# Six tiles' out-projection and router moved between the attention units; both maps' scores side by side; two fixed expert slots

**Trace summary.** The page is one execution under the profiler, slowest core; times in us unless marked ns, Lnnn a source line. Parts: engine busy times, 40 slices in busy tenths (PEclk is TensorE's granted clock), DMA queues, the critical chain, the costliest instruction groups (busy, mean ns, idle before and its releaser), DMA issues.

```text
span 930.0 us, 16391 instructions
## 1 busy us (share of the span) xinstructions
PE 814.1 (88%) x6283; PEld 509.2 (55%) x6283; DVE 565.2 (61%) x922; ACT 442.7 (48%) x856; POOL 258.0 (28%) x172
## 2 busy tenths in 40 slices
PE   3999988888999999967899999995289999999885
PEld 2766643354646644324566755552277787676641
DVE  6743569765454613168688734435685677788848
ACT  5432120568562312136567624433435757767723
POOL 2113986521332000020000000000334573443204
PEclk9999999979999999988899999997579999999988
DMA  8415886401033368853000015332697879999864
GB/s 305 99 49 174 247 271 196 156 0 46 1 97 92 123 209 264 259 191 114 0 2 1 1 68 182 136 115 90 207 327 239 285 244 303 297 317 341 236 206 183
DMA packets 98883, 155.08 MB, mean 167 GB/s; under 512 B 13671, under 2 KB 63399, under 8 KB 98802
## 3 DMA queue, kind: packets, MB, share of 16 engines
q1 hardware_dynamic: 91266, 132.97, 43.2%
q0 software_dynamic: 5920, 17.32, 7.4%
q10 hardware_dynamic: 1616, 3.70, 1.1%
HBM read 129.30 MB, written 27.81 MB: 169 GB/s over the span
## 4 chain that ended last, share of the span: by engine, by line
PE 56%; DVE 16%; ACT 9%; issue 6%; DMA 6%; SPq 3%; POOL 3%; DVEq 0%; ACTq 0%; POOLq 0%
PE ps L2239 14%; PE ps L2240 13%; PE ps L2241 13%; PE ps L2578 2%; POOL kv L891 2%; DVE mxs L1827 2%; DMA w_reg<-in_w_up 2%; ACT w_reg L1153 1%; PE ps L2458 1%; DVE w_reg L1499 1%; DMA gt<-q_scratch 1%; PE ps L2566 1%; PE ps L2663 1%; DVE gbc L1552 1%; ACT hT_reg L1361 1%
## 5 line engine op out<-in xcount | busy, mean ns | idle before, releaser
L891 POOL TENSOR_TENSOR kv<-kv,gt 128x1024 f32<-128x1024 f32 x32 | 80.6, 2543 | 49.7 <-DMA kv<-in_cache_k 49.7
L2239 PE MATMUL ps<-hT_reg,w_reg 128*128 128x344 f16 x288 | 89.6, 311 | 2.7 <-DVE hT_reg L1511 2.7
L961 POOL DMA_INDIRECT sum_scratch<-kv,dest x24 | 67.9, 2828 | 83.0 <-DMA sum_scratch<-kv,dest 75.1
L2241 PE MATMUL ps<-hT_reg,w_reg 128*128 128x344 f16 x288 | 89.6, 311 | 0.0
L919 POOL TENSOR_TENSOR rst<-rst,neghalf 128x1 f32<-128x1 f32 (+3 forms) x27 | 23.7, 879 | 237.4 <-DVE rst L1808 237.4
L2240 PE MATMUL ps<-hT_reg,w_reg 128*128 128x344 f16 x288 | 89.5, 311 | 0.0
L2239 PE MATMUL ps<-w_reg,hT_reg 128*128 128x512 f16 x192 | 73.0, 380 | 1.9 <-ACT kv L1142 1.9
L2240 PE MATMUL ps<-w_reg,hT_reg 128*128 128x512 f16 x192 | 72.8, 379 | 0.0
L2241 PE MATMUL ps<-w_reg,hT_reg 128*128 128x512 f16 x192 | 72.8, 379 | 0.0
L1265 ACT ACTIVATE hT_reg<-ps,mxn 128x128 f32<-128x128 f32 (+7 forms) x64 | 47.1, 739 | 50.8 <-DVE mxn L1828 45.3
L2239 PE MATMUL ps<-hT_reg,dg_reg 128*128 128x128 f16 (+4 forms) x256 | 54.7, 237 | 2.0 <-DVE hT_reg L2067 2.0
(11 more groups left out here) (422 smaller groups left out, 2128.7 us busy)
## 6 DMA issues: line engine op xcount, KB each, us to landing
kv<-in_cache_k SPq DMA_DIRECT2D x64, 256.0 KB, 3.3
w_reg<-in_w_gate SPq DMA_DIRECT2D x16, 1024.0 KB
w_reg<-in_w_up SPq DMA_DIRECT2D x16, 1024.0 KB
w_reg<-in_w_down SPq DMA_DIRECT2D x16, 1024.0 KB
w_reg<-in_w_in SPq DMA_DIRECT2D x12, 1024.0 KB, 7.2
mix_reg<-in_cache_v SPq DMA_DIRECT2D x32, 256.0 KB, 3.0
kv<-in_cache_v SPq DMA_DIRECT2D x32, 256.0 KB, 3.0
mix_reg<-in_x_prompt SPq DMA_DIRECT2D x8, 512.0 KB, 8.5
```

The lines of the kernel that those rows point to most:

```text
L891: pool.tensor_tensor(pg, pg, qbc[:, b % 2].unsqueeze(1).to_broadcast([P, 2, 512]), ALU.mult).then_inc(s_kq, 1)
L961: pool.indirect_dma_start(out=sumd[:, :], out_offset=bass.IndirectOffsetOnAxis(ap=dest[0:r, 2 * e + g:2 * e + g + 1], axis=0), in_=yb[0:r, ...
L2239: pe.matmul(out, lh, rh, start=start, stop=False)
L2241: return pe.matmul(out, ll, rh, start=False, stop=stop)
```

**Old kernel.**

| what | value |
|---|---|
| time, median of 3 runs | 932.97 us (928.83 to 937.24) |
| the profiled execution's own time / its span | 931.81 us / 930.0 us |
| busy over the span | TensorE 88%, VectorE 61%, ScalarE 48%, GpSimd 28% |
| TensorE busy in 400 to 440 us | 28.29 of 40 us, granted clock 0.83 |
| TensorE busy in 440 to 480 us | 35.91 of 40 us, granted clock 0.91 |
| TensorE busy in 480 to 520 us (units of tiles 5 to 7) | 39.75 of 40 us |
| TensorE busy in 560 to 600 us (out-projections) | 40.00 of 40 us |
| TensorE busy in 640 to 680 us (router's decisions) | 13.66 of 40 us, granted clock 0.53 |
| 760 to 800 us (experts) | TensorE 39.28 of 40 us, DMA engines 0.93 busy |
| 800 to 860 us (experts) | TensorE 57.25 of 60 us, DMA engines 1.02 busy |

**Task.**

```python
def diff_attend(q, k, v, lam, q_pos, k_pos):
    q1, q2 = jnp.split(q, 2, axis=-1)
    k1, k2 = jnp.split(k, 2, axis=-1)
    mask = k_pos[None, :] <= q_pos[:, None]
    def probs(qa, ka):
        s = jnp.einsum('bqhd,bkhd->bhqk', qa, ka).astype(jnp.float32) * scale
        return jax.nn.softmax(jnp.where(mask, s, -jnp.inf), axis=-1)
    w = probs(q1, k1) - lam * probs(q2, k2)
    return jnp.einsum('bhqk,bkhv->bqhv', w.astype(v.dtype), v)
...
    diff_o = rmsnorm(diff_o, diff_g) * (1.0 - lam_init)
    mix = jnp.concatenate([gla_o.reshape(B, L, GLA_V), diff_o.reshape(B, L, DIFF_V)], axis=-1)
    x = x + mix @ w_out
    x = x + hier_moe(rmsnorm(x, norm2), w_rg, b_rg, w_re, b_re, w_gate, w_up, w_down)
```

**Change tried.** The out-projection, residual add, norm, transposes of h and router product of tiles 0 to 5 (EARLY = 6) are spread over the attention units from u = 11 on, a quarter of a tile's product per unit. The product gets bank 5 for itself. The transposes of the attention weights, those of h and the router's product share bank 4; each waits until the earlier contents have been read. The tiles' h lies in regions that are free during attention, so expert 0's first weights are asked for after the last early transpose. In the units from 16 on, the scores of the two maps alternate matmul by matmul, as they did in the shorter ones, and wait for both exponentials of the unit before. The splits of the third and fourth piece of w_out move from units 2 and 6 to units 6 and 9. The sample tokens' norm moves into unit 21 and after it. The fixed expert slots become two instead of three, so the capacities change from 208, 208, 208, 212, 200, ... to 208, 208, 212, 200, ... with one more slot of 128 at the end.

```diff
-FIXED = 3
+FIXED = 2
...
-DEC_AT = 4
+EARLY = 6
+DEC_AT = 21
...
+        xb = kv[:, 0].rearrange("p (s d) -> p s d", s=2)
+        h2e = kv[:, 1, 0:1024]
+        h2Te = kv[:, 1, 1024:2048].bitcast(F16).rearrange("p (l k t) -> p l k t", l=2, k=KC)
+        h2se = w_reg[:, 0:2048].bitcast(F16).rearrange("p (s d) -> p s d", s=2)
...
-        WO_AT = (2, 6)
+        WO_AT = (6, 9)
...
-            sp.wait_ge(s_wol, KC // 2)
-            load_gate_up(0)
+            sp.wait_ge(s_dcm, 1)
+            for t in range(2):
+                sp.dma_start(xb[:, t], x_p[t]).then_inc(s_xr[t], 16)
+            for t in range(EARLY):
+                sp.wait_ge(s_x1, 2 * (t + 1))
+                sp.dma_start(sumd[t * P:t * P + P], xb[:, t % 2]).then_inc(s_x1o, 16)
+                if t + 2 < EARLY:
+                    sp.wait_ge(s_h2, t + 1)
+                    sp.wait_ge(s_x1o, 16 * (t + 1))
+                    sp.dma_start(xb[:, t % 2], x_p[t + 2]).then_inc(s_xr[t % 2], 16)
+                sp.wait_ge(s_h2h, t + 1)
+                sp.wait_ge(s_h2l, t + 1)
+                sp.dma_start(h2d[1 + t * P:1 + t * P + P], h2se[:, t % 2]).then_inc(s_h2o[t % 2], 16)
             sp.wait_ge(s_wTe, FILL0[UN])
             sp.wait_ge(s_pv, UN)
-            for t in range(-2, NT + 1):
+            for t in range(EARLY, EARLY + 2):
+                sp.dma_start(xr[:, t % 2], x_p[t]).then_inc(s_xr[t % 2], 16)
+            for i in range(2):
+                sp.wait_ge(s_h2o[i], 16 * (EARLY // 2))
+            sp.wait_ge(s_h2T, 2 * EARLY)
+            load_gate_up(0)
...
                 if e + 3 < NE:
                     sp.wait_ge(s_mlo, 2 * e + 4)
-                    if e + 3 == FIXED:
-                        sp.wait_ge(s_re, 4)
                     load_gate_up(e + 3)
...
             load_gate_up(1)
             sp.wait_ge(s_mlo, 2)
             sp.wait_ge(s_gx[0], y_sent(0))
+            sp.wait_ge(s_re, 4)
             load_gate_up(2)
             load_down(1)
...
-                        act.activation(wT[:, v % 2, 4 * f:4 * f + w], ps[:, 4 + (FILL0[v] + f) % 2, 0:P * w].rearrange(
+                        act.activation(wT[:, v % 2, 4 * f:4 * f + w], ps[:, 4, 0:P * w].rearrange(
                             "p (j q) -> p j q", j=w), ACT.Copy).then_inc(s_wTe, 1)
+                if u % H == 3 and 0 <= (u - 19) // H < EARLY:
+                    t = (u - 19) // H
+                    for lo in range(2):
+                        act.wait_ge(s_h2T, 2 * t + lo + 1)
+                        if t and lo == 0:
+                            act.wait_ge(s_rt, t)
+                        act.activation(h2Te[:, lo], bank16(4).rearrange("p (k t) -> p k t", k=KC),
+                                       ACT.Copy).then_inc(s_hTh, 1)
...
+                if u % H == 3 and 0 <= (u - 15) // H < EARLY:
+                    t = (u - 15) // H
+                    x1_square(t, xb[:, t % 2])
+                if u % H == 1 and 0 <= (u - 17) // H < EARLY:
+                    t = (u - 17) // H
                     act.wait_ge(s_h2, t + 1)
+                    if t == 0:
+                        act.wait_ge(s_wol, KC // 2)
                     if t >= 2:
                         act.wait_ge(s_h2o[t % 2], 16 * (t // 2))
-                        act.wait_ge(s_h2T, t - 1)
-                    act.activation(h2s[0:r, t % 2, 0:D], h2[0:r, t % 2], ACT.Copy).then_inc(s_h2h, 1)
-                if t == DEC_AT:
+                        act.wait_ge(s_h2T, 2 * (t - 1))
+                    act.activation(h2se[:, t % 2, 0:D], h2e, ACT.Copy).then_inc(s_h2h, 1)
...
+            def add_early(t, half):
+
+                cs = slice(512 * half, 512 * half + 512)
+                dve.wait_ge(s_xr[t % 2], 16 * (t // 2 + 1))
+                dve.wait_ge(s_om, 2 * t + half + 1)
+                dve.scalar_tensor_tensor(xb[:, t % 2, cs], ps[:, 5, :], ISC2, xb[:, t % 2, cs], ALU.mult,
+                                         ALU.add).then_inc(s_x1, 1)
+
+            def logits(v, bank):
+                r = rows(v)
+                dve.wait_ge(s_rt, v + 1)
+                dve.scalar_tensor_tensor(lg[0:r, v], ps[0:r, bank, 0:NG + NE], ISC2, br[0:r], ALU.mult,
+                                         ALU.add).then_inc(s_rtr, 1)
...
+                if u % H == 1 and 0 <= (u - 13) // H < EARLY:
+                    add_early((u - 13) // H, 0)
+                if u % H == 3 and 0 <= (u - 15) // H < EARLY:
+                    add_early((u - 15) // H, 1)
+                if u % H == 1 and 0 <= (u - 21) // H < EARLY:
+                    logits((u - 21) // H, 4)
                 if u < UN:
                     maxima(u)
...
+                if u % H == 2 and 0 <= (u - 18) // H < EARLY:
+                    t = (u - 18) // H
+                    if t >= 2:
+                        dve.wait_ge(s_h2o[t % 2], 16 * (t // 2))
+                        dve.wait_ge(s_h2T, 2 * (t - 1))
+                    dve.wait_ge(s_h2h, t + 1)
+                    dve.tensor_tensor(h2se[:, t % 2, D:2 * D], h2e, h2se[:, t % 2, 0:D],
+                                      ALU.subtract).then_inc(s_h2l, 1)
...
+                if u % H == 0 and 0 <= (u - 16) // H < EARLY:
+                    t = (u - 16) // H
+                    rooted("x", t)
+                    if t:
+                        dve.wait_ge(s_h2l, t)
+                    dve.scalar_tensor_tensor(h2e, xb[:, t % 2], rst[:, t:t + 1], gbc[:], ALU.mult,
+                                             ALU.mult).then_inc(s_h2, 1)
...
+            held = [0, 0, 0]
+
+            def bank4_free():
+
+                for done, count in zip((s_wTe, s_hTh, s_rtr), held):
+                    if count:
+                        pe.wait_ge(done, count)
+
+            def fill(v, f):
+                i = v // H
+                pe.wait_ge(s_wc, v + 1)
+                bank4_free()
+                w = min(4, i + 1 - 4 * f)
+                for j in range(w):
+                    ins = pe.transpose(ps[:, 4, P * j:P * j + P],
+                                       prob[:, v % 3, 0, P * (4 * f + j):P * (4 * f + j) + P], ident[:])
+                ins.then_inc(s_wT, 1)
+                held[0] += 1
+
+            def early_product(t, q):
+
+                half, part = q // 2, q % 2
+                cs = slice(512 * half, 512 * half + 512)
+                pe.wait_ge(s_wol, KC // 2)
+                if 2 * t + half and not part:
+                    pe.wait_ge(s_x1, 2 * t + half)
+                if part:
+                    pe.wait_ge(s_ml, MIXED + t + 1)
+                for k in range(4 * part, 4 * part + 4):
+                    ins = split_mm(ps[:, 5, :], mixh[:, k, span(t)], mixl[:, k, span(t)], wo_hl[k // 4][0][:, k % 4, cs],
+                                   wo_hl[k // 4][1][:, k % 4, cs], k == 0, k == KC - 1)
+                if part:
+                    ins.then_inc(s_om, 1)
+
+            def early_transpose(t, lo):
+                pe.wait_ge(s_h2h, t + 1)
+                pe.wait_ge(s_h2l, t + 1)
+                bank4_free()
+                for k in range(KC):
+                    ins = pe.transpose(bank16(4)[:, P * k:P * k + P],
+                                       h2se[:, t % 2, D * lo + P * k:D * lo + P * k + P], ident16[:])
+                ins.then_inc(s_h2T, 1)
+                held[1] += 1
+
+            def early_router(t):
+                pe.wait_ge(s_wrs, 1)
+                bank4_free()
+                for k in range(KC):
+                    ins = split_mm(ps[:, 4, 0:NG + NE], h2Te[:, 0, k], h2Te[:, 1, k], wrh[:, k], wrl[:, k], k == 0,
+                                   k == KC - 1)
+                ins.then_inc(s_rt, 1)
+                held[2] += 1
+
+            for u in range(UN + 9):
                 if u < UN:
                     i, h = u // H, u % H
                     n = (i + 1) * P
-                    if 2 <= u < 16:
-                        pe.wait_ge(s_p, 2 * (u - 1))
+                    if u >= 2:
+                        pe.wait_ge(s_p, 2 * (u - 1) if u < 16 else 2 * u)
                     q = slice(P * i, P * i + P)
-                    for m in range(2) if u >= 16 else ():
-                        hp = slice(DK * m, DK * m + DK)
-                        pe.wait_ge(s_p, 2 * (u - 1) + m + 1)
-                        sc = scores(u, m)
-                        for c in range(0, n, 512):
-                            ks = slice(c, min(n, c + 512))
-                            split_mm(sc[:, ks], qdh[hp, h, q], qdl[hp, h, q], kdh[hp, h, ks], kdl[hp, h, ks],
-                                     True, ks.stop < n)
-                        pe.matmul(sc[:, P * i:P * i + P], identb[:], maskb[:], start=False, stop=True).then_inc(s_qk, 1)
-                    for c in range(0, n if u < 16 else 0, 512):
+                    for c in range(0, n, 512):
                         ks = slice(c, min(n, c + 512))
                         own = ks.stop == n
```

(190 more changed lines are left out.)

19 lines of the change are left out of this document (6 added, 13 removed).

**Forecast.** TensorE was taken to bound the kernel, busy all the time from 480 to 630 us, so only holes could be won. Terms -6 -8 -18 -4 +33 +4 = +1 us gave 933 us, between 905 and 960.

**Effect.** New time over old: 1.0371, so slower.

The changed kernel takes 970.4 us (median of 4 runs, 962.02 to 972.43) against 933.04 us before: a ratio of 1.0371, with a 95% interval of 1.0326 to 1.0416, so it is 3.7% slower. The forecast was 933 us, within 905 to 960; the result lies outside.

What follows compares the result with a forecast made beforehand.

Steps and rivals of the forecast that it cites:

- the clock: Attention units: a lower clock counted only around the short units' holes, within their 8 us gain; long units' waits as idle time.
- the end: After attention: transposes of h through bank 4 and the later load and split of expert 0 add 4 us.
- The bank wait: Long units: second transposed half waits for ScalarE's copy of the first in bank 4; 2.3 us in 14 units, 33 us.
- Scores side by side: Long units: scoring both maps together takes 1 to 1.3 us off each of 16 units, 18 us.
- The later splits of w_out: Units' first stage: its 7 us wait for a piece of w_out, asked for four units later, gives 6 us.
- The filled short units: Short units: moved work fills 3.5 us idle of 10; with the lower clock right after, a gain of 8 us.
- The smaller expert slot: Experts: a third fixed slot of 208 columns becomes one of 128, gaining 4 us as weight loads nearly fill the DMA engines.
- The strongest way to the other side: Long units: the stall is half as long because the projections' slack lets ScalarE run ahead; about 915 us; no chance given.

**Why the prediction was wrong.**

The main cause of the slowdown is a wait in TensorE's queue. In the long attention units both halves of the transposed weights go through PSUM bank 4; the second half waits for ScalarE's copy of the first, which stands behind two exponentials of a newer unit, and the moved projections stand behind that wait. In the changed kernel TensorE idles 29.7 us there in 13 units and 2.3 us in the last one, 32 us. With only the order changed, the projection ahead of the second transposes, the kernel took 931.8 us instead of 970.4 us.

The forecast had this wait. It missed because of two other terms, the clock and the end: of the 37 us between the forecast and the measured time they are some 15 and 17 us by the working below, and the rest is mostly gains smaller than forecast.

- **The bank wait, forecast at 2.3 us in each of 14 units, 33 us: right.** It measured 32 us. Put alone into the kernel before, where it is 1.1 us a unit, it made 962.1 us of 933 us.
- **The first step that failed: the sum had no term for the clock in the long units.** The forecast gave a gain for a better clock in the short units and priced each wait at its own length. After the change the granted clock over the long units is 0.90, where it was 1.00. Within the long units it falls first at about 481 us, after TensorE had been busy for only 6.1 of the 10 us from 470 to 480 us; it returns and falls several times. From unit 18's scores to unit 31's the stretch grew by 67.8 us. The 13 quarters of a product are 33.6 us of that (156 matmuls, 0.2155 us apart at full clock), three tiles' transposes and router products 5.2 us, more idle time 30.7 us (31.6 against 0.9), and the scores give back some 17 us (13 units, about 1.3 us each). What is left is about 15 us, by difference. The granted clock bears it out: a tenth of 132.4 us is 13 us. The kernel with the order mended gives the same picture: 36.0 us off this stretch, 24.1 us of them idle time and 12 us not, with the clock at 0.98. Over whole executions the clock was 0.920 to 0.928 in all four of the changed kernel, 0.932 to 0.948 with the order mended and 0.939 to 0.951 before. The Trainium skill, "TensorE: Matmul & The Clock Gate", section "A second HAM failure mode: psum-queue depth-cycling", says that small idle gaps between groups of matmuls while PSUM banks are cycled can make the clock swing between its two levels. The trace agrees that it swings with gaps of at most 2.5 us, with starts 0.43 us and 0.22 us apart within one group of matmuls; but here it is one bank that is waited for, not several in turn.
- **The second step that failed: the end, forecast at +4 us for the transposes of h through bank 4 and the later load and split of expert 0.** Between unit 31's scores and the end of tile 7's product the kernel before took 103.4 us; less the 51.8 us of five products and 5.2 us of transposes and router products that moved ahead, 46 us were due, and it took 64 us: +18 us. TensorE idles 11.7 us of it, against 0.9 us before, and a granted clock of 0.89 is worth up to 7 us more; it falls to 0.60 between 643 and 654 us. Then come +4.9 us up to the last transposes of h and +0.8 us up to the experts: 24 us in all, of which 2.3 us are the last bank wait: 21 us against the 4 us forecast. The kernel with the order mended has the same end, 64.8 us, so it does not come from that order. The timeline after shows the start of it:

```profile
643.66 0.18 DVE L1891 SCALAR_TENSOR_TENSOR lg<-ps,br 128x20 f32<-128x20 f32 x1 [5.86 <-PE ps L2327]
644.00 1.02 POOL L940 TENSOR_TENSOR rst<-rst,neghalf 128x4 f32<-128x4 f32 x1 [7.52 <-DVE rst L1857]
645.25 1.13 DVE L1976 SCALAR_TENSOR_TENSOR gt<-ps,comb,dgain 128x128 f32<-128x128 f32 x4
646.43 1.11 PE L2578 MATMUL ps<-ident,gt 128*128 128x128 f32 x4 [2.80 <-DVE gt L1976]
```

  Tile 4's router product stands behind the whole product of tile 6 in TensorE's queue; VectorE waits for it, and tile 7's norm stands behind that in VectorE's queue, so TensorE waits 2.8 us for tile 7. And expert 0's first weights, asked for only after the last early transpose, hold up the residual add of tile 7 by way of their split, as the chain of waits after shows:

```profile
651.46 9.54 DMA w_reg<-in_w_up
661.02 1.92 ACT dg_reg L1364
663.00 2.17 issue
665.17 1.29 DVE dg_reg L1996 x2
```

  The "issue" is VectorE's half of the split (2.29 us from 662.97 in the timeline). The chain makes this look longer than it is: TensorE works on tile 7's product until 664.7 us, so the second half of the add could not have come before, and the split costs it about 1 us. These two were read from the trace, not tried, and they leave most of the 24 us without a cause that was tested.
- **Scores side by side, forecast at -18 us: the matmul time came, the gain did not.** Both maps' twelve matmuls take 1.40 us where one map took 1.57 us. The Trainium skill, "TensorE: Matmul & The Clock Gate", section "The mechanism" of its part on packing small matmuls, has matmuls on different row groups of the array run at the same time, and these rows agree. From unit 18's scores to unit 31's TensorE was busy for 104.4 us at full clock with the maps in turn, and for 88.9 us at 0.98 with the maps side by side and the order mended: about 17 us less. But with both scores ending together, both maxima come after them, and the bank wait is longer by just that. The forecast had this too, since it counted the first map's maximum, 1.3 us, in the 2.3 us. It did not set the two against each other: with the maps in turn again the wait was 1.2 us a unit instead of 2.3 us, the clock stayed at 1.00, and the kernel took 959.1 us, 11 us less. In the kernel before, side by side alone gave 936.4 us: 21.6 us of waiting for exponentials.
- **The smaller gains.** The later splits of w_out, forecast at -6 us, gave at most 3.5 us (29.8 to 26.3 us from unit 0's scores to unit 10's). The filled short units, forecast at -8 us: from unit 10's scores to unit 18's it took 8.4 us more with 18.1 us of product moved in, so 9.7 us were saved; three long units' shorter scores are within that, which leaves about 6 us. The smaller expert slot, forecast at -4 us, gave 1.6 us from the first expert matmul to the end. Each of these is read from one execution of either kernel.
- **The strongest way to the other side,** a stall half as long because ScalarE runs ahead, did not come: the wait is 1.9 to 2.5 us in every long unit. By the code ScalarE could not run ahead, since in its own order the copy stands behind exponentials that need the newest scores.

Why the mended order only draws level with the kernel before: the gains of the early units and of the scores are eaten by the later end, which the kernel with the mended order keeps (its clock there is 0.92, and TensorE is busy 52 of 65 us).

**What to carry to other kernels.**

Before independent work is moved into a stage to fill holes, write down each engine's queue order with its waits: work fills a hole only if it stands ahead of the wait in that queue, and a buffer taken away from a ring turns the consumer's queue order into the producer's wait. Price a wait of TensorE at more than its length when it recurs in a stage that had run at full clock: here 31 us more of idle time came with some 13 us at the lower clock. Set two terms that share a chain against each other, here the 17 us of shorter scores and the 14 us of longer waits behind them. And work out the end too: here the tail, with five tiles' products gone from it, idled 11.7 us where it had idled 0.9 us.

**What the runs showed of the hardware that was not expected.**

Waits of 1.9 to 2.5 us once in 8 to 11.5 us went with a granted clock of 0.90 in a stretch that had run at 1.00 (changed kernel), and with these waits mostly filled or halved it was 0.98 and 1.00. Shorter waits are no safe sign: with 1.1 us a unit it was 0.87 in the kernel before with one bank, about half of that ahead of the first wait of a long unit. There the clock stood at 0.50 for 30 us while TensorE was busy all but 0.2 us, where the kernel before came back after 7 us; no run shows why. And the releaser printed beside a wait can be wrong for a whole group: of 29.7 us at one line, 18.6 us were put down to a VectorE instruction and 7.1 us to issue, and only 4.0 us to the ScalarE copy that was waited for.
